# Norms of keys and queries summed by ScalarE from turned tiles, and running sums of squares in the last stage, in a hybrid decoder layer

## What was changed

In `delta_and_attention` the 8 matmuls of `norms`, the ACT square over 1024 columns and the copy of the sums go. The 8 transposes of the raw tiles move from the start of a chunk to the end of the chunk before: 4 (keys) ahead of L1077, 4 (queries) behind it (`turn_raw`). ACT squares the turned tiles out of PSUM, one head at a time, and lets the instruction's accumulator sum each row: 4 activations 128x128 after slot 10, 4 after slot 11.

In `embedding_gate` each tile is squared as soon as it is gated (a tile later on ACT) and DVE adds the squares one by one to `acc`. The root, the reciprocal and the scaling of block b move into block b + 1: root after its first sigmoid, reciprocal after its first product, the 8 scalings after its second. POOL adds and SP stores in halves of 4 tiles; in the last block DVE adds the second half.

```diff
@@ -805,17 +805,17 @@
...
-            def square(c):
-                act.wait_ge(raw_loaded, c * 16 + 16)
-                act.activation(squares[:, :, :], raw[:, 0:8, :], ACT.Square).then_inc(squared, 1)
-            def keep_norms(c):
-                act.wait_ge(norms_done, c + 1)
-                act.activation(ss[:, :], bank(3)[:, 0:16].rearrange("p (h two) -> p h two", two=2)[:, :, 0], ACT.Copy).then_inc(ss_kept, 1)
+            def square(c, n, first=False):
+                if not first:
+                    act.wait_ge(roots_done, c)
+                act.wait_ge(kq_raw_turned, 2 * c + n + 1)
+                for h in range(4 * n, 4 * n + 4):
+                    m = act.activation(squares[:, h, :], col(bank(n), h % 4), ACT.Square, accum_out=ss[:, h:h + 1])
+                m.then_inc(squared, 1)
             def roots(c):
-                act.wait_ge(ss_kept, c + 1)
+                act.wait_ge(squared, 2 * c + 2)
                 act.activation(rr[:, :], ss[:, :], ACT.Sqrt, bias=eps[:, 0:1]).then_inc(roots_done, 1)
@@ -862,17 +862,17 @@
...
                         act.activation(Y[TOP, :], half_bank(0)[TOP], ACT.Copy).then_inc(z_copied, 1)
-                    if more and level == 2:
-                        square(c + 1)
-                    if more and level == 4:
-                        keep_norms(c + 1)
                     slot(c, par, level + 3)
...
                 slot(c, par, 10)
+                if more:
+                    square(c + 1, 0)
                 slot(c, par, 11)
+                if more:
+                    square(c + 1, 1)
                 act.wait_ge(o_done, c + 1)
@@ -885,8 +885,8 @@
...
-            square(0)
-            keep_norms(0)
+            square(0, 0, True)
+            square(0, 1, True)
             roots(0)
@@ -984,19 +984,14 @@
...
-            def norms(c):
-                pe.wait_ge(squared, c + 1)
-                for i in range(8):
-                    m = pe.matmul(bank(3)[:, 2 * i:2 * i + 2], squares[:, (4 + i) % 8, :], ones[:, 0:2], start=True, stop=True)
-                m.then_inc(norms_done, 1)
+            def turn_raw(c, n):
+                pe.wait_ge(raw_loaded, c * 16 + 16)
+                for h in range(HEADS):
+                    m = pe.transpose(col(bank(n), h), raw[:, 4 - 4 * n + h, :], ident)
+                m.then_inc(kq_raw_turned, 1)
             def chunk(c, par, more=True):
-                pe.wait_ge(raw_loaded, c * 16 + 16)
-                for n, first in ((0, 4), (1, 0)):
-                    for h in range(HEADS):
-                        m = pe.transpose(col(bank(n), h), raw[:, first + h, :], ident)
-                m.then_inc(kq_raw_turned, 1)
                 slot(c, par, 0)
@@ -1042,9 +1037,6 @@
...
                     m.then_inc(z_done, 1)
-                    if more and level == 3:
-                        pe.wait_ge(m_done, c + 1)
-                        norms(c + 1)
                     slot(c, par, level + 3)
@@ -1071,11 +1063,13 @@
...
                 if more:
-                    pe.wait_ge(ss_kept, c + 2)
+                    turn_raw(c + 1, 0)
                 pe.wait_ge(w_copied, c + 1)
...
                 m.then_inc(p1_done, 1)
+                if more:
+                    turn_raw(c + 1, 1)
                 slot(c, par, 11)
@@ -1093,8 +1087,8 @@
...
-            norms(0)
-            pe.wait_ge(ss_kept, 1)
+            turn_raw(0, 0)
+            turn_raw(0, 1)
             with pe.Fori(0, NC // 2 - 1) as j:
@@ -1168,7 +1162,7 @@
...
                 dve.tensor_scalar(coef[:, :], rr[:, 4:8], DK ** -0.5, None, ALU.mult).then_inc(coef_steps, 1)
-                dve.wait_ge(kq_raw_turned, c + 1)
+                dve.wait_ge(kq_raw_turned, 2 * c + 2)
                 dve.tensor_tensor(heads(kn[:, :]), heads(bank(0)), per_head(rr[:, 0:4]), ALU.mult).then_inc(k_scaled, 1)
@@ -2548,7 +2542,8 @@
...
         gated = sbuf("pf_gated", [P, 2, KD, TB], F32)
-        sq = sbuf("pf_sq", [P, KD, TB], F32)
+        sq = sbuf("pf_sq", [P, 2, TB], F32)
+        acc = sbuf("pf_acc", [P, TB], F32)
         ssum = sbuf("pf_ssum", [P, TB], F32)
@@ -2581,11 +2576,13 @@
...
         y_done = sem("pf_y_done")
+        last_y_done = sem("pf_last_y_done")
         stored = (sem("pf_stored0"), sem("pf_stored1"))
...
         AHEAD = 4
+        halves = (slice(0, KD // 2), slice(KD // 2, KD))
@@ -2614,13 +2611,18 @@
...
                     load_p(b + 2)
-                sp.wait_ge(y_done, b + 1)
-                sp.dma_start(t["y"][b], x[:, par]).then_inc(stored[par], 16)
+                for half in range(2):
+                    k = halves[half]
+                    if b == NB - 1 and half:
+                        sp.wait_ge(last_y_done, 1)
+                    else:
+                        sp.wait_ge(y_done, 2 * b + half + 1)
+                    sp.dma_start(t["y"][b][:, k, :], x[:, par, k, :]).then_inc(stored[par], 16)
                 if b < NB - 2:
-                    sp.wait_ge(stored[par], landed(b, par))
+                    sp.wait_ge(stored[par], landed(b, par, 2))
                     load_x(b + 2, par)
             for par in range(2):
-                sp.wait_ge(stored[par], 16 * ((NB + 1 - par) // 2))
+                sp.wait_ge(stored[par], 32 * ((NB + 1 - par) // 2))
@@ -2635,10 +2637,12 @@
...
-            def add(b, par):
-                pool.wait_ge(scaled_done, b + 1)
+            def add(b, par, n=2):
                 pool.wait_ge(x_lo_odd_done, b * (KD // 2) + KD // 2)
-                pool.tensor_tensor(x[:, par], x[:, par], gated[:, par], ALU.add).then_inc(y_done, 1)
+                for half in range(n):
+                    k = halves[half]
+                    pool.wait_ge(scaled_done, b * 2 + (half + 1))
+                    pool.tensor_tensor(x[:, par, k, :], x[:, par, k, :], gated[:, par, k, :], ALU.add).then_inc(y_done, 1)
@@ -2646,7 +2650,7 @@
...
                 add(2 * j + 1, 1)
-            add(NB - 1, 0)
+            add(NB - 1, 0, 1)
@@ -2664,20 +2668,31 @@
...
-            def block_work(b, par, more):
+            def square(b, par, j):
+                act.wait_ge(gated_done, b * KD + (j + 1))
+                if j >= 3:
+                    act.wait_ge(sums_done, b * (KD - 1) + (j - 2))
+                act.activation(sq[:, j % 2, :] if j else acc[:, :], gated[:, par, j, :], ACT.Square).then_inc(squares_done, 1)
+            def root(b):
+                act.wait_ge(means_done, b + 1)
+                act.activation(ssum[:, :], mean_ps[:, 0:TB], ACT.Sqrt, bias=eps[:, 0:1]).then_inc(roots_done, 1)
+            def block_work(b, par, more, first=False):
                 if not isinstance(b, int) or b >= 2:
-                    act.wait_ge(y_done, b - 1)
+                    act.wait_ge(y_done, b * 2 - 2)
                 for j in range(KD):
-                    if isinstance(b, int) and b == 0 and j + AHEAD < KD:
+                    if first and j + AHEAD < KD:
                         split_w(j + AHEAD)
...
                     act.activation(gated[:, par, j, :], gate_ps[:, j % 2, 0:TB], ACT.Sigmoid).then_inc(sigmoids_done, 1)
-                act.wait_ge(gated_done, b * KD + KD)
-                act.activation(sq[:, :, :], gated[:, par], ACT.Square).then_inc(squares_done, 1)
-                act.wait_ge(means_done, b + 1)
-                act.activation(ssum[:, :], mean_ps[:, 0:TB], ACT.Sqrt, bias=eps[:, 0:1]).then_inc(roots_done, 1)
+                    if j:
+                        square(b, par, j - 1)
+                    elif not first:
+                        root(b - 1)
+                square(b, par, KD - 1)
@@ -2687,12 +2702,13 @@
...
                 split_w(j)
-            block_work(0, 0, True)
+            block_work(0, 0, True, True)
             with act.Fori(1, NB // 2) as j:
...
             block_work(NB - 1, 0, False)
+            root(NB - 1)
@@ -2700,8 +2716,8 @@
...
             def mean(b):
-                pe.wait_ge(sums_done, b + 1)
-                pe.matmul(mean_ps[:, 0:TB], ones_mean[:, :], ssum[:, :], start=True, stop=True).then_inc(means_done, 1)
+                pe.wait_ge(sums_done, b * (KD - 1) + (KD - 1))
+                pe.matmul(mean_ps[:, 0:TB], ones_mean[:, :], acc[:, :], start=True, stop=True).then_inc(means_done, 1)
@@ -2754,9 +2770,27 @@
...
-            def block_work(b, par, more):
+            def add_square(b, j):
+                dve.wait_ge(squares_done, b * KD + (j + 1))
+                if j >= 2:
+                    dve.wait_ge(sums_done, b * (KD - 1) + (j - 1))
+                dve.tensor_tensor(acc[:, :], acc[:, :], sq[:, j % 2, :], ALU.add).then_inc(sums_done, 1)
+            def invert(b):
+                dve.wait_ge(roots_done, b + 1)
+                dve.reciprocal(rstd[:, :], ssum[:, :]).then_inc(recips_done, 1)
+            def scale(b, par):
+                dve.wait_ge(recips_done, b + 1)
+                for k in range(KD):
+                    m = dve.scalar_tensor_tensor(gated[:, par, k, :], gated[:, par, k, :], gain[:, k:k + 1],
```

(33 more changed lines are left out.)

## What the kernel has to compute

```
proj = rmsnorm(x) @ w_in               # deltanet q,k,v | gate | logits | attention q,k,v
q, k = l2norm(q) * DN_DK ** -0.5, l2norm(k)      # 4 heads of 128: the sums of squares at issue
o_dn = gated_delta_chunked(q, k, v, beta, g)     # triangular solve in each chunk, then a state update
o_at = dilated_attention_prompt(...)             # 8 heads of 64, three (window, dilation) pairs
x += rmsnorm(concat(A, B) @ w_out);  x += rmsnorm(SwiGLU(rmsnorm(x)))
x += rmsnorm(sigmoid(x @ w_ple_gate) * (p @ w_ple_proj)) # the last stage
```

## Baseline

| | us |
|---|---|
| device time, median of 3 runs (lowest, highest) | 4159.49 (4156.65, 4162.06) |
| the profiled execution's own time | 4153.71 |
| its span, first to last instruction | 4151.9 |
| outside the span | 1.81 |
| PE busy, PEld busy | 3564.3, 3370.2 |
| DVE, ACT, POOL busy | 1519.6, 1152.6, 820.3 |

### Its profile

One profiled execution on the slowest core, in us unless ns is written; L12 is line 12 of the kernel. 1 busy time (PEld: TensorE's weight loads), 2 busy tenths in 40 slices (PEclk: granted clock), 3 DMA queues, 4 the chain that ended last, 5 costly groups with the idle time before them and its releaser, 6 DMA issues. The chain is left out here.

```text
span 4151.9 us, 61683 instructions
## 1 busy us (share of the span) xinstructions
PE 3564.3 (86%) x25194; PEld 3370.2 (81%) x25194; DVE 1519.6 (37%) x1923; ACT 1152.6 (28%) x2113; POOL 820.3 (20%) x428
## 2 busy tenths in 40 slices
PE   7998999678888888846684999999999799997886
PEld 6898999467777777736673999999999799997885
DVE  6542122245565656644286100000000134442443
ACT  4111122155455555510232111011011144332322
POOL 3010111111111111111320101111011155553122
PEclk9999999688999999965897999999999899998998
DMA  3223334333322333263433443311111255553210
GB/s 111 59 68 75 132 146 167 108 107 89 78 67 76 88 88 81 55 178 99 139 130 137 144 160 122 126 56 41 41 61 41 97 178 199 194 186 130 108 72 34
DMA packets 266412, 443.19 MB, mean 107 GB/s; under 512 B 56019, under 2 KB 209427, under 8 KB 250820
## 3 DMA queue, kind: packets, MB, share of 16 engines
q1 hardware_dynamic: 266252, 440.79, 33.3%
HBM read 300.13 MB, written 174.14 MB: 114 GB/s over the span
## 5 line engine op out<-in xcount | busy, mean ns | idle before, releaser
L78 PE MATMUL pd_prod<-pd_h_hi,pd_whi 128*128 128x412 f32 x1760 | 614.6, 349 | 33.8 <-DVE pd_h_lo L2259 33.8
L79 PE MATMUL pd_prod<-pd_h_hi,pd_wlo 128*128 128x412 f32 x1760 | 616.0, 350 | 0.0
L80 PE MATMUL pd_prod<-pd_h_lo,pd_whi 128*128 128x412 f32 x1760 | 615.9, 350 | 0.0
L78 PE MATMUL pa_proj<-pa_h_hi,pa_whi 128*128 128x412 f32 x1160 | 411.0, 354 | 55.2 <-DVE pa_h_lo L408 24.4
L79 PE MATMUL pa_proj<-pa_h_hi,pa_wlo 128*128 128x412 f32 x1160 | 410.0, 353 | 0.0
L80 PE MATMUL pa_proj<-pa_h_lo,pa_whi 128*128 128x412 f32 x1160 | 408.6, 352 | 0.0
L2268 DVE TENSOR_TENSOR pd_act<-pd_prod,pd_gate 128x412 f32<-128x412 f32 x110 | 64.6, 587 | 907.0 <-PE pd_prod L80 907.0
L78 PEld LDWEIGHTS pd_prod<-pd_h_hi,pd_whi 128*128 128x128 f32 x1760 | 331.1, 188 | 37.7 <-issue 29.6
L78 PE MATMUL pe_prod<-pe_ahi,pe_whi 128*128 128x412 f32 x880 | 312.4, 355 | 29.2 <-DVE pe_alo L2485 22.6
L79 PEld LDWEIGHTS pd_prod<-pd_h_hi,pd_wlo 128*128 128x128 f32 x1760 | 331.2, 188 | 2.2
L80 PEld LDWEIGHTS pd_prod<-pd_h_lo,pd_whi 128*128 128x128 f32 x1760 | 331.0, 188 | 1.4
(11 more groups left out here) (356 smaller groups left out, 6278.4 us busy)
## 6 DMA issues: line engine op xcount, KB each, us to landing
pe_w<-in_w_down SPq DMA_DIRECT2D x80, 704.0 KB, 4.0
scratch_at<-pa_work SPq DMA_DIRECT2D x24, 1024.0 KB, 4.4
pb_qkv<-scratch_at SPq DMA_DIRECT2D x32, 768.0 KB, 6.9
scratch_a<-pd_act SPq DMA_DIRECT2D x22, 1030.0 KB, 5.2
pd_w<-in_w_gate_up SPq DMA_DIRECT2D x44, 512.0 KB, 5.8
out_new_cache_k<-in_cache_k SPq DMA_DIRECT2D x8, 2046.0 KB, 11.1
out_new_cache_v<-in_cache_v SPq DMA_DIRECT2D x8, 2046.0 KB, 16.2
pa_w<-in_w_in SPq DMA_DIRECT2D x29, 512.0 KB, 5.7
```

What stands on the lines that cost most here:

```text
L78: pe.matmul(out, w_hi, a_hi, start=first, stop=False)
L79: pe.matmul(out, w_lo, a_hi, start=False, stop=False)
L80: return pe.matmul(out, w_hi, a_lo, start=False, stop=last)
```

## A guess before measuring

The attention stage was taken as a chain through PE, ACT and DVE, the last stage as bound by PE when fed. Attention -24, between blocks -37.5 and the end -12 gave -73.5 us: 4159.5 to 4086 us, range 4072 to 4108.

## Timing with the edit

Change in run time: -2.1%.

The changed kernel takes 4070.58 us (median of 4 runs, 4068.43 to 4072.07), the kernel before 4160.77 (4 runs, 4156.65 to 4166.21): ratio 0.9786, 95% interval 0.9773 to 0.9798.

The account below looks back on a forecast made before the run.

Parts of the forecast that it names:

- the 5.8 us between a profiled execution and the median: Whole kernel: the median of the runs lies 5.8 us above the profiled execution, carried over to the forecast.
- the first term of the attention sum: Attention, level 3: the norm matmuls leave the path in 15 chunks at 1.88 us each, -28.2 us.
- Added at the chunk's end: Attention, chunk's end: two sets of four transposes delay PE by 0.47 and 0.20 us, with gaps 0.75 a chunk.
- Moved at the chunk's start: Attention: without the transposes, first scores 0.83 us sooner at six loop turns; 0.23 won at nine other boundaries; chunk 0 uncounted.
- ACT's squares: Attention, chunk's end: eight squares at 0.38 us, 1.5 for four, hidden by the state update and DVE's copy.
- Rival 1: Attention, chunk's end: `osq` or the root becomes last, `osq` releasing L1093 instead of DVE; 1.4 us a chunk, +21; chance 0.13.
- Rival 4: Attention, ACT's squares: function table loads make the kernel slower than before, up to +140 us, 4226 us; chance 0.02.
- Last stage, between blocks: Last stage: PE stays fed, so four block periods shrink from 222.7 us to 46.3 each, -37.5 us.
- Rivals 2 and 3: Last stage: POOL locks DVE out during x's split, +16 us, chance 0.1; another wait returns the full 37.5, chance 0.03.
- The end: Last stage, after the last sigmoid: shorter square, reduction, scaling, add and store, -12 us, 22 us to the span's end.
- The lock of DVE by POOL: End of last stage: two-input DVE instructions and POOL's add exclude each other for a whole instruction, laid nearly end to end.
- The 3 us that I put on its absence: End of last stage: if DVE and POOL ran side by side, the end would gain 3 us more, -15.

Follow-up runs that it names:

- last_only: The kernel before with only the last stage changed, its attention stage left as it was; 4106.51 us, ratio 0.9870.
- no_norms: The kernel before with the norm matmuls and ACT's copy of their sums left out in 15 chunks; 4119.53 us, ratio 0.9898.
- narrow: The changed kernel with eight matmuls of 2 columns put back at level 3 of 15 chunks; 4103.49 us, ratio 0.9859.
- wide: The changed kernel with eight matmuls of 128 columns put at level 3, where the norms stood; 4089.19 us, ratio 0.9839.
- after_again: The changed kernel unaltered, run once more on another occasion beside the kernel before; 4059.74 us, ratio 0.9769.

## Review

### Why the prediction missed, point by point

The time came out 15.4 us below 4086. By the prediction's own terms: attention -17.9, last stage +1.2, the stages that nothing touched +5.0, and the 5.8 us between a profiled execution and the median, carried over, were 2.1 (-3.7).

**The step that failed** is the first term of the attention sum: "`norms` leaves the path in 15 chunks: 15 x 1.88 = 28.2 us". The mechanism was right, the size was not. It measured 40.9 (35.3 against the windows of `last_only`), because behind the norms PE also fell to 1.2 GHz in nine of the 15 windows, which cost the matmuls there 1.3 to 1.5 us more each time; `no_norms`, `narrow` and `wide` show it. I priced them on chunks 14 and 15, and chunk 14 is one of the six undisturbed. The same cut through all 15 chunks, which the trace of before held, would have given it: 103.22 us with norms, against 4.15 in chunk 15, which has none, so 103.22 - 15 x 4.15 = 41.0. With 40.9 in the first term the attention sum is -36.7 and the time 4073.3, inside the range. The bounds, too, were put on what is added at the chunk's end and none on this term. They don't come out of their own terms either: -24.3 + 21 + 0.6 is -2.7 and not -10, and -24.3 - 15 x 0.28 - 1 is -29.5 and not -31.

**Added at the chunk's end**: 0.75 us a chunk forecast, 0.49 measured (7.3 / 15); 4.0 us of the miss. From U's copy to the weight loads of the product by the state (L1077 before, L1069 after) it is 1.20 us before and 1.52 after, so the first set costs 0.32 and not 0.47; from there to the loads of the outputs (L1084, L1078) 1.94 and 2.08, so the second costs 0.14 and not 0.20. The 0.1 for gaps at the edges was not there.

**Moved at the chunk's start**: the six turns -3.3 where -5.0 was laid down (6 x 0.83), the nine others -4.3 where I took -2.1, and chunk 0 -1.8 where I took nothing: 2.3 us of the miss.

**ACT's squares** are hidden, as said, with 1.0 and not 1.5 us a set and no table load ahead of them (65 loads in the whole kernel, before and after). Rival 1 did not occur: DVE's state, not `osq`, released the average in all chunks. With the squares doubled its sign appears, at 0.38 us a chunk, where it had 1.4. Rival 4 is out.

**Last stage, between blocks**: -39.5 for -37.5. Rivals 2 and 3 did not occur, no add was late and x was not waited for within the four periods; at the stage's start the first sigmoid came 2.3 us later than before and that of j = 6 3.0, which took the surplus back. In `after_again` they are 0.2 and 1.2 later, so that most of it belongs to the execution.

**The end**: 22.2 us where 22 was forecast, -11.8 for -12. The lock of DVE by POOL is there as laid down: 3.4 us in the scalings. The 3 us that I put on its absence are not shown, for no run has the two side by side; with both adds on DVE the end is 1.4 us shorter.

**The chances** add up to 1.00 with the forecast and the four rivals, so there is no unnamed rest, and faster should have had 0.98 and not 0.96.

### What to carry to other kernels

Price a step on all its repetitions, not on the one pair that isolates it: cut each chunk between the same two landmarks, and look at the granted clock of each cut. A few matmuls with very few columns in a chain on TensorE can cost the matmuls behind them nearly as much again as they take themselves (here 1.3 to 1.5 us beside 1.87); if they must stand there, more columns at the same number of weight loads were cheaper here, and another engine's accumulator, where that engine had time to spare, cheaper still. When a long vector step is moved into a gap, add up all its instructions first.

### What the hardware showed that I had not expected

- Behind eight matmuls of 2 columns with 16 weight loads (1.95 us, PE recorded busy for 7.4 of the window's 7.5 us) the granted clock fell to 1.2 GHz in 5, 9 and 10 of 15 places in three kernels (`last_only`, before, `narrow`); behind eight of 128 columns (2.05 us) in none of 15. The Trainium skill, page "TensorE: Matmul & The Clock Gate", section "What's actually happening", has a gate set by how busy the array has been. The two levels agree with the rows (1.00 and 0.50 in chunk 8). The profile's busy time doesn't tell the two kernels apart (7.40 of 7.51 us in `narrow`, 6.04 of 6.14 in `wide`), and no run here shows what else the gate goes by.
- The same attention code had five such windows in one kernel's execution and nine in another's, worth 5.6 us of 4100, and the first stage, the same in all these kernels, took between 727.6 and 740.7 us, so that a single edit under 0.2% is read from its stage, not from the time.
- A square of 128x128 out of PSUM with its sum read takes ACT 0.25 us from one to the next, the exponential of that size out of SBUF, with its sum read, 0.38.
